# An encoder layer on eight cores: gating projection six chunks behind, transposes at a chunk's end, casts and weight stores in the pass's last chunks

**Profiler page.** The page is one execution under the profiler, slowest core; times in us unless marked ns, Lnnn a source line. Parts: engine busy times, 40 slices in busy tenths (PEclk is TensorE's granted clock), DMA queues, the critical chain, the costliest instruction groups (busy, mean ns, idle before and its releaser), DMA issues.

```text
span 2227.4 us, 36710 instructions; the slowest of 8 cores (2210.4 to 2227.4 us)
## 1 busy us (share of the span) xinstructions
PE 2175.1 (98%) x11605; PEld 1082.8 (49%) x11605; DVE 1473.1 (66%) x3137; ACT 983.3 (44%) x1689; POOL 935.8 (42%) x1640
## 2 busy tenths in 40 slices
PE   6998999999999999999999999999999999999998
PEld 3444444545454545454545576444444444444443
DVE  3675567565555556564646488787878888888773
ACT  4884443324242414141424355555454554554442
POOL 3443334243434353434343254444444444444443
PEclk9999999999999999999999999999999999999999
DMA  9999977995786869686895982011111111111102
GB/s 199 242 248 213 232 160 168 219 301 178 260 224 243 220 247 235 236 230 250 211 271 187 310 222 66 31 56 58 57 58 58 57 58 58 58 57 39 39 31 84
DMA packets 107401, 354.72 MB, mean 159 GB/s; under 512 B 9168, under 2 KB 41552, under 8 KB 86864
## 3 DMA queue, kind: packets, MB, share of 16 engines
q1 hardware_dynamic: 71952, 314.06, 44.0%
q0 software_dynamic: 35264, 38.31, 12.4%
HBM read 320.12 MB, written 94.63 MB: 186 GB/s over the span
## 4 chain that ended last, share of the span: by engine, by line
PE 91%; DMA 5%; SPq 1%; DVE 1%; issue 1%; POOL 0%; ACT 0%; another core or an unknown queue 0%; DVEq 0%; ACTq 0%; POOLq 0%
PE pb L745 32%; PE pb L795 26%; PE pb L825 13%; PE pb L738 13%; DMA z_scr<-kT 3%; DMA T<-w_in 2%; PE pb L752 1%; PE pb L759 1%; DMA v_scr<-v 1%; PE pb L975 1%; PE pb L777 1%; PE pb L958 1%; PE pb L964 1%; PE pb L961 1%; PE pb L807 0%
## 5 line engine op out<-in xcount | busy, mean ns | idle before, releaser
L795 PE MATMUL pb<-HB,WUP 128*128 128x512 bf16 (+1 forms) x3168 | 666.4, 356 | 2.6 <-DVE acc L1412 2.6
L745 PE MATMUL pb<-hT,wbuf 128*128 128x512 bf16 x2304 | 529.6, 379 | 0.0
L1752 POOL TENSOR_TENSOR actT<-acc 128x128 bf16<-128x128 f32 x704 | 299.9, 457 | 466.3 <-DVE acc L1425 426.0
L795 PEld LDWEIGHTS pb<-HB,WUP 128*128 128x128 bf16 x3168 | 309.8, 98 | 308.1 <-issue 4.2
L1145 ACT ACTIVATE acc<-pb,cb,cw 128x512 f32<-128x512 f32 x352 | 272.9, 775 | 400.2 <-PE pb L795 397.1
L825 PE MATMUL pb<-WDN,actT 128*128 128x512 bf16 x1364 | 344.6, 379 | 0.0
L745 PEld LDWEIGHTS pb<-hT,wbuf 128*128 128x128 bf16 x2304 | 220.7, 98 | 230.3
L1423 DVE SCALAR_TENSOR_TENSOR acc<-pb,cw,acc 128x510 f32<-128x510 f32 x308 | 230.6, 749 | 1.6
L1419 DVE SCALAR_TENSOR_TENSOR acc<-pb,cw,acc 128x511 f32<-128x511 f32 x308 | 227.9, 740 | 0.0
L825 PEld LDWEIGHTS pb<-WDN,actT 128*128 128x128 bf16 x1364 | 131.7, 97 | 156.3
L1418 DVE SCALAR_TENSOR_TENSOR acc<-edge,cw,acc 128x1 f32<-128x1 f32 x308 | 97.3, 316 | 159.3 <-ACT acc L1145 159.1
(11 more groups left out here) (163 smaller groups left out, 2922.8 us busy)
## 6 DMA issues: line engine op xcount, KB each, us to landing
wbuf<-wblk SPq DMA_DIRECT2D x117, 1024.0 KB, 8.6
xb<-x_scr SPq DMA_DIRECT2D x62, 512.0 KB, 4.1
out<-xb SPq DMA_DIRECT2D x31, 512.0 KB, 2.6
sg<-x SPq DMA_DIRECT2D x22, 512.0 KB, 21.3
wup_b<-w_up POOLq DMA_DIRECT2D x11, 1024.0 KB, 16.2
WUP<-wup_b SPq DMA_DIRECT2D x11, 1024.0 KB, 16.7
xr<-x SPq DMA_DIRECT2D x16, 512.0 KB, 7.8
yr<-x SPq DMA_DIRECT2D x16, 512.0 KB, 11.4
```

The lines of the kernel that those rows point to most:

```text
L745: ins = e.matmul(bank(*key), lhsT=w[:, kb, (b % 4) * 128:(b % 4) * 128 + 128], rhs=rhs[:, kb, :], start=(kb == 0), stop=(kb == 7))
L795: ins = e.matmul(up_pair(K)[:, t * 512:t * 512 + 258] if j == 0 else up_bank(K), lhsT=WUP[ch // 4][:, kb, (ch % 4) * 128:(ch % 4) * 128 + ...
L1752: ins = tt(out=actT[:, slot[j, i, c4][0], :], in0=acc[2 * (p % 2)][:, c4 // 2, r], in1=acc[2 * (p % 2) + 1][:, c4 // 2, r], op=ALU.mult)
```

**Old kernel.**

- runs, median (lowest to highest): 2231.7 us (2228.79 to 2231.84), 3 runs
- the profiled execution: time: 2229.29 us
- its span on the slowest core (4): 2227.4 us
- spans of the eight cores: 2210.4 to 2227.4 us
- busy: TensorE, VectorE, ScalarE, GpSimd: 98%, 66%, 44%, 42% of the span
- DMA: 354.72 MB, 159 GB/s over the span

**Task.**

```python
h = rmsnorm(x, g_pre_mix)                                # (B, 4096, 1024)
q, k, v, g, u, sv, a_ret, a_sgu = split(h @ w_in)        # 512, 512, then six of 1024
# retention: 4 heads, chunks of 128, one scan per direction with its own decays
#   o_n = intra-chunk (q k^T * decay) v + (q * xi) R_n,   R_{n+1} = decay * R_n + k^T (v * zeta)
o = layernorm(forward + backward);  y_ret = (o * silu(g)) @ w_ret_o
# spatial gating unit: chunks of 128 positions, 4 groups of 256 columns
z = layernorm(gelu(sv));  mixed = w_spatial[group] @ z_chunk + b_spatial
y_sgu = (gelu(u) * mixed) @ w_sgu_o
x1 = x + rmsnorm((sigmoid(a_ret) * y_ret + sigmoid(a_sgu) * y_sgu) @ w_out, g_post_mix)
hid = depthwise_conv3(rmsnorm(x1, g_pre_ffn) @ w_up) + conv_b      # 2 x 2816 columns
a, b = split(hid);  out = x1 + rmsnorm((gelu(a) * b) @ w_down, g_post_ffn)
```

**Patch.** LAG goes from 5 to 6, and from step 6 on the row transpose H of chunk r + 2 stands behind the gating projection of step r instead of ahead of the keys. The casts are issued later, and the three blocks are stored from wbuf to wblk in steps 28 to 30. WO0 and WO1 are no longer cast to wblk ahead of pass 2: for tile 1 they are cast straight into SBUF (WO1 into the two gsv buffers once the last z is written, WO0 into its slot of the ring), and SyncE stores them to wblk from there. In the feed-forward part the first two products are issued between the root calculations of tile 7's WO, the last add of x1 moves from VectorE to GpSimd, the copy to HB moves from step 4 to step 9, and `front` stands ahead of the product in its step.

```diff
-CAST_R = [4, 7, 10, 13, 16, 19, 22, 25, 28, 30]
+CAST_R = [8, 12, 15, 18, 21, 24, 26, 28, 29, 31]
-LAG = 5
+LAG = 6
-WSEQ = [(j, k) for j in range(NST + 1) for k in blocks_of(j)]
+WSEQ = [(j, k) for j in range(NST + 1) for k in blocks_of(j) if (j, k) != (1, 'WO1')]
...
+            wo1_early = gsvs[:].rearrange("p n d -> p (n d)").bitcast(BF16).rearrange("p (k n) -> p k n", k=8)
...
-            freeq = [(q, 0) for q in range(NQ)]
+            freeq = [(q, 0) for q in list(range(81, 93)) + list(range(81)) + [93, 94]]
...
                 def wready(j, k):
+                if j == 1 and k[:2] == 'WO':
+                    return d_wo[int(k[2])], 16
...
-                    if r % 4 == 3 and 2 <= u <= NW - NSV + 1:
-                        b = NSV + u - 2
+                    if NCHUNK - 4 <= r < NCHUNK - 1:
+                        b = NSV + r - (NCHUNK - 4)
                         e.wait_ge(d_wc[b], 16)
                         e.dma_start(out=wblk[b], in_=wbuf[b][:].rearrange("p k n -> p (k n)")).then_inc(d_wst, 16)
...
+                        if kn[:2] == 'WO' or n - NW == WIDX[1, 'WO0']:
+                            e.wait_ge(d_wst, 16 * (NW - NSV + 2))
...
+                    if j == 1:
+                        for n in range(2):
+                            e.wait_ge(*wready(1, 'WO%d' % n))
+                            e.dma_start(out=wblk[len(BLK) - 2 + n], in_=wslot(1, 'WO%d' % n).rearrange(
+                                "p k n -> p (k n)")).then_inc(d_wst, 16)
                     if j > 0:
                         store_x1(j - 1, 0)
...
                 for r in range(4, NCHUNK):
-                    if r + 2 < NCHUNK:
+                    if r < LAG:
                         htrans(r + 2)
                     key_mm(r)
...
                     if r >= LAG:
                         sv(r - LAG)
+                        if r + 2 < NCHUNK:
+                            htrans(r + 2)
...
                 for r in range(4, NCHUNK):
-                    if r + 2 < NCHUNK:
+                    if r < LAG:
                         ht(r + 2)
...
+                    if LAG <= r < NCHUNK - 2:
+                        ht(r + 2)
                     if r >= LAG + 1:
                         z_stats(r - LAG - 1)
...
-                            for n in range(2):
+                            for n in range(0 if k == NCHUNK - 1 else 2):
                                 t = xrow[c][:, n * 512:(n + 1) * 512]
...
-                            if c == 0 and s == (0 if P > 0 else 4) and j + 1 < NT:
+                            if c == 0 and s == (0 if P > 0 else 9) and j + 1 < NT:
...
+                def wo_load(n):
+                    if n == 0:
+                        e.wait_ge(*wread(WIDX[1, 'WO0'] - NW))
+                    else:
+                        e.wait_ge(v_z, NCHUNK)
+                    e.dma_start(out=wslot(1, 'WO%d' % n), in_=w_cols('WO%d' % n).rearrange(
+                        "(kb p) c -> p kb c", p=128)).then_inc(d_wo[n], 16)
...
+                def act_product(K):
...
+                    e.wait_ge(f_ga, p + 1)
+                    e.wait_ge(f_cv, 2 * K + 2)
+                    if K == 1:
+                        e.wait_ge(v_m2, 8 * NST)
+                        e.wait_ge(p_ro, 8 * NST)
+                    if K == 7:
+                        e.wait_ge(p_wo, 8 * NST)
...
                             wo_rstd(c)
+                            if j == NST and c in (0, 2):
+                                act_product(c + 1)
...
                     if j == NST:
                         wo_roots()
+                        e.wait_ge(d_xr[3], 16 * NST)
+                        for n in range(2):
+                            t = xrow[3][:, n * 512:(n + 1) * 512]
+                            tt(out=t, in0=t, in1=tmp[n][:], op=ALU.add)._wait_ge(v_x1, 2 * NCHUNK - 1 + n).then_inc(g_xs, 1)
...
-                        for b in range(NSV + len(CAST_R), len(BLK)):
+                        for b in range(NSV + len(CAST_R), len(BLK) - 2):
                             to_scratch(b)
+                        wo_load(1)
...
+                        if j == 0 and b == 4:
+                            wo_load(0)
...
                         if s == 2 + late(P) and front_of(P) is not None:
                             front(front_of(P))
+                        if j < NT:
+                            K = STEPS * j + c * PER + s
+                            if K % 2 == 1 and K > 3:
+                                act_product(K)
```

More of the change, by code:

```diff
@@ L211, in build_nc @@
             tr, ts_, ys = T3[:, 0], T3[:, 1], T3[:, 2]
+            gsv = [gsvs[:, n, :] for n in range(2)]
+            wo1_early = gsvs[:].rearrange("p n d -> p (n d)").bitcast(BF16).rearrange("p (k n) -> p k n", k=8)
             wk_ = T3[:, 0]
@@ L393, in build_nc @@
                         place(('SV', r - LAG, n), ALL, a_gs, 2 * (r - LAG) + n + 1)
+                    if r + 2 < NCHUNK:
+                        place(('H', r + 2), ALL, v_hT, r + 3)
             for m in range(NCHUNK - LAG, NCHUNK):
@@ L459, in wslot @@
             def wslot(j, k):
-                return wbuf[(NSV + WIDX[j, k]) % NW]
+                if (j, k) == (1, 'WO1'):
+                    return wo1_early
+                return wbuf[(NSV + WIDX[j, k]) % NW][:]
             def wready(j, k):
+                if j == 1 and k[:2] == 'WO':
+                    return d_wo[int(k[2])], 16
                 n = NSV + WIDX[j, k]
@@ L465, in wready @@
                     return d_wc[n], 16
-                return d_w[n % NW], 16 * (n // NW)
+                q = NSV + WIDX[1, 'WO0']
+                return d_w[n % NW], 16 * (n // NW - (1 if q < n and (n - q) % NW == 0 else 0))
             def wread(n):
@@ L561, in load_w @@
                         b = BLK.index(kn)
-                        if n < 2 * NW:
+                        if (jn, kn) == (1, 'WO0'):
+                            continue
+                        if NW <= n < 2 * NW:
                             e.wait_ge(d_wst, 16 * (NW - NSV))
-                        if b >= NW:
+                        if kn[:2] == 'WO' or n - NW == WIDX[1, 'WO0']:
+                            e.wait_ge(d_wst, 16 * (NW - NSV + 2))
+                        elif b >= NW:
                             e.wait_ge(d_cast[(b - NW) // 2], 32)
@@ L699, in sync_prog @@
                             e.dma_start(out=hT[:].rearrange("p k t -> p (k t)"), in_=h_scr[j + 1]).then_inc(d_h, 16)
-                            load_w(j + 1, 'WO1')
+                            load_w(j + 1, 'WO1' if j > 0 else 'WO0')
                         else:
@@ L1641, in gpsimd_prog @@
                     z_root(m)
+                def act_product(K):
+                    j, k = divmod(K, STEPS)
+                    i = k // 2
+                    p = NJ * j + i
+                    e.wait_ge(f_ga, p + 1)
[5 more added lines that the diff above has]
+                        e.wait_ge(p_wo, 8 * NST)
+                    if K == 23:
+                        e.wait_ge(v_x1, 8 * NST)
+                        e.wait_ge(v_xs, 8 * NST - 2)
+                        e.wait_ge(g_xs, 2)
+                    freed = max(slot[j, i, c4][1] for c4 in range(4))
+                    if freed > 0:
+                        e.wait_ge(f_dn, freed)
+                    for c4 in range(4):
+                        r = slice((c4 % 2) * 128, (c4 % 2) * 128 + 128)
+                        ins = tt(out=actT[:, slot[j, i, c4][0], :], in0=acc[2 * (p % 2)][:, c4 // 2, r],
+                                 in1=acc[2 * (p % 2) + 1][:, c4 // 2, r], op=ALU.mult)
+                    ins.then_inc(f_act, 1)
                 for j in range(NST + 1):
```

36 lines of the change are left out of this document (10 added, 26 removed).

**After the run.** Faster: a run takes 0.83% less time than it did.

The kernel after takes **2213.8 us** (median) against 2231.8 us before on the same chip, a ratio of 0.9917 with a 95% interval of 0.9888 to 0.9947. On a second chip it took 2209.1 us against 2224.4, 0.9932 [0.9917, 0.9946]. Some executions are longer, with a lower granted clock on one die or both: the ratios and all the medians but 2213.8 (2213.6 without one such execution) leave them out, and old_casts, profiled in one, is read on cores 0 to 3.

The account below looks back on a forecast made before the run. It took the first pass as bound by TensorE with a DMA queue that never drains until the x loads end. Gains 18.1 + 2.1 + 6.5 = 26.7 us gave 2205.0; 2 added for a short stall made 2207, range 2201 to 2212.

Parts of the forecast that it names:

- The z stalls: First pass: later casts and weight stores remove both waits on late z stores, 18.1 us with slow clock; bounds 0 to 18.1.
- Six chunks behind: Start of the gating projections: one more chunk of lag gains 3.1 us, loses 1 to new waits, net 2.1 us.
- The cast wait: First gating projection: TensorE's 1.7 us wait on SV1's cast and the slow clock there go, worth 3.1 us.
- Transposes at a chunk's end: VectorE's order in a chunk of the first pass: the key rotation comes 2.4 us later, at no cost given the slack.
- the slack of 6.0 us: TensorE's cover at VectorE's z write before the change, from 13.88 - 7.91; 3.6 us is left after it.
- The last chunks: Chunks 24 to 31 take the moved casts and stores, 77 us of demand in 76; cost 0 to 11 us, taken as 0.
- the tail stalls: Rival: the z store of chunks 22 and 23 lands in 15 to 22 us; 2211 to 2218 us, middle 2214; chance 0.12.
- over 11 us in chunk 31: Sign of being wrong: a z store issued in chunk 31 takes over 11 us to land.
- The estimate of 12.4 us with one weight store ahead: Late chunks: a z store beside a cast and behind one weight store needs up to 12.4 us, a stall of about 1.
- WO: Direct first loads of WO0 and WO1 for j = 1 are hidden and their stores cost nothing: zero.
- The feed-forward start: Start of the feed-forward part: 3.8 us from the reordered adds, copy and products plus 2.7 from front: 6.5, range 0 to 6.5.
- First Q on core 4 at 334 to 336: Sign of being right: the first Q projection on core 4 starts at 334 to 336 us instead of 355.01.

Follow-up runs that it names:

- old_casts: The kernel after with casts and weight stores back at their old places; ratio to the kernel before 0.9948 [0.9918, 0.9978], median 2215.7 us.
- casts_wo: The kernel before with the late casts and stores and the direct first loads of WO0 and WO1; ratio to the kernel before 0.9943, median 2213.0 us.
- wo_only: The kernel before with the direct first loads of WO0 and WO1 alone; ratio to the kernel before 0.9997, median 2223.8 us.
- no_lag: The kernel after with LAG = 5 and the row transposes at a chunk's start; ratio to the kernel before 0.9926, median 2207.3 us.
- stats_first: The kernel after with VectorE's statistics of z ahead of the row transposes; ratio to the kernel before 0.9914, median 2204.9 us.
- casts_only: The kernel before with only the new places of casts and weight stores; ratio to the kernel before 1.0008, median 2226.5 us.
- both_again: The kernel after with z statistics ahead of the row transposes and weight stores in steps 24 to 26; ratio to the kernel before 0.9906, median 2204.2 us.

**Why the prediction was right, and where it was not.**

**The z stalls: right in cause; right in size on core 4, too large for the time elsewhere.** The stalls are gone in every kernel with the late casts, and in old_casts VectorE has one again on three of four cores. Core 4 of the first pair gave back what was forecast, 18.0 us of 18.1. But in the profile before TensorE's waits on the key rotation in mid-pass are 1.9 us on one core and 13.2 on another, and on the other chips, where the kernel before is 7 us faster to begin with, casts_wo against wo_only, which differ by the late casts alone, is 0.9943 against 0.9997: 12 us, with an interval of 9 either way; the first Q of the slowest core moves from 347.7 to 336.7. The step that failed is to price with one core of one execution what the slowest of eight loses on any chip. No run moved the casts without the weight stores, so how the 12 us divide between them is open. Part of what old casts cost goes by ScalarE's wait for v_scr stores (old_casts), which the prediction did not price.

**Six chunks behind: wrong in sign.** The cast wait went; in no_lag it is 0 to 4.3 us, 2.2 on average, of 3.1 forecast. The loss to GpSimd's kz and ScalarE's v was put at 1 and measured 0.77 + 1.96: in the trace of after, ScalarE's copy of the values at 78.56 waits 6.54 us for a v_scr store, which the prediction did not look at.

**Transposes at a chunk's end: "costs nothing while the slack of 6.0 us is there" failed.** The 2.4 us by which the key rotation is pushed back were right, and the 4.5 to 5.5 us of slack behind K are there. But other work is pushed back with it. In steps 26 and 28 VectorE does setup work right behind the rotation (wspT, and CT for 2.15 us), and TensorE's back product waits for the bank that this work reads. That path had less slack than 2.4 us: 0.86 + 2.60 us on all eight cores, and slow clock behind it on three or four of them. With the previous point the lag part costs 4.1 us at the first Q instead of giving 2.1. With the statistics first (stats_first) it costs nothing: first Q 334.2 on average, against 334.6 in no_lag.

**The last chunks: the rival "the tail stalls" came true beside the forecast.** The store of chunks 22 and 23, with 11 us of slack, landed in 12.4 to 21.5 us over the eight cores, VectorE stood 1.3 to 8.1 us on six of them, and core 0's rest is 1873.0 instead of 1866.4: up to 6.6 us, of 0 taken. The prediction named over 11 us in chunk 31 as a sign of being wrong. The demand of 77 us in 76 was near (share 1.05 on core 0, 0.91 on core 4). What failed is "should be nearly through by then": with the queue full, weight stores ahead of a z store are not, and taking all three away brought the landing from 16.5 to 20.7 us down to 10.2 to 12.9. The estimate of 12.4 us with one weight store ahead was the lower end of what was measured. The Trainium skill, "DMA: Bandwidth & Descriptors", section "Issuing engines are not separate DMA queues", says that transfers issued by SyncE and by GpSimd interleave on the same 16 engines. The traces agree: with the weight stores gone, the z store still took 10.2 to 12.9 us beside GpSimd's casts, against 2.9 in the kernel before.

**WO: "zero" was right alone and wrong in company.** Alone 0.9997. But with the late casts, without it, the whole gain went into tile 0: casts_only 1.0008. The prediction named "a wait of TensorE on wbuf at j = 0" as a sign of being wrong, yet costed the edit by whether WO's own load is hidden and not by what its casts hold up.

**The feed-forward start: right**, 6.0 us in the trace and 5.6 in the time, of 6.5.

**Sum.** In the first pair the miss can be added up. For core 4 the prediction had a first Q at 355.0 - 18.1 - 2.1 = 334.8 and a span of 2200.7; measured are 340.85 and 2207.3. The first Q came 14.2 us sooner: 18.0 from the z stalls, less 3.8 lost elsewhere in pass 1, where the lag part should have given 2.1. From there to the end it took 1866.45 us of 1865.9. That is 6.6 us over. The slowest core was core 0, 5.2 us longer: by the tail its rest has 6.6 more, and its first Q is 1.3 sooner. Of these 11.8 us the forecast had kept 2 for a stall and 3 too many for the way from the span to the median (4.3 taken, 1.3 measured): 6.8, which is 2213.8 - 2207. So that the time fell on the 2214 of "the tail stalls" is luck: that rival had the tail alone, and about half of the 11.8 us came from the lag part.

From the runs of the other chips: late casts with the WO edit 12.7 (0.9943), the feed-forward start 5.8, the lag part with its waits -1.3 (0.9932 against 0.9926, within scatter), together 17.2 where 15 were measured; casts_wo's interval alone is wider than the difference. "First Q on core 4 at 334 to 336" missed, "1866 us from there" held on that core and not on core 0.

**What to carry to other kernels.**

When an operation is pushed back on an engine, walk down everything behind it until the next hand-over, in the steps that differ from the rest (setup work, the last rounds) too: the slack at the first reader says nothing of the second. Taking casts out of a stretch with full queues moves them against the next deadline, and that deadline comes nearer by what was gained; price the edit that relieves it together with the move, as either alone shows nothing. And a stall that differs from core to core and from chip to chip has a range as its price, not the figure of one core in one profile.

**What was not expected of the hardware.**

The share of busy DMA engines tells little of what gets through: 213 GB/s in casts_only and 266 in casts_wo from 400 to 440 us, both at a share of 1.00. A share of 1.05 with weight stores ahead held a z store up for 21.5 us (core 0), and 1.09 without them for 15.0 (both_again, core 0): the share alone does not set the landing.
